# A decoder layer on eight cores: activations turned by transfers instead of by TensorE, with the output weight scaled in unit 0

**Profiler page.** The page is one execution under the profiler, slowest core; times in us unless marked ns, Lnnn a source line. Parts: engine busy times, 40 slices in busy tenths (PEclk is TensorE's granted clock), DMA queues, the critical chain, the costliest instruction groups (busy, mean ns, idle before and its releaser), DMA issues.

```text
span 2614.6 us, 43856 instructions; the slowest of 8 cores (2604.5 to 2614.6 us)
## 1 busy us (share of the span) xinstructions
PE 2517.9 (96%) x15089; PEld 1353.2 (52%) x15089; DVE 1194.1 (46%) x2083; ACT 887.6 (34%) x1408; POOL 377.6 (14%) x553
## 2 busy tenths in 40 slices
PE   6999999999978899999999999999999999999997
PEld 4757575666643444444444544544544544544573
DVE  1242423333243453654654654644744644654624
ACT  2112121111114234454354354354364363353220
POOL 1010101011030010210310301301301301301201
PEclk9999999999988999999999999999999999999999
DMA  9959664546588964465444544444355344444431
GB/s 192 156 135 154 171 81 85 81 65 113 82 253 178 238 199 154 138 189 197 143 141 137 146 147 141 134 165 154 105 163 168 105 154 154 121 164 133 158 106 57
DMA packets 121860, 376.29 MB, mean 144 GB/s; under 512 B 18688, under 2 KB 37248, under 8 KB 118528
## 3 DMA queue, kind: packets, MB, share of 16 engines
q1 hardware_dynamic: 90368, 276.78, 33.2%
q0 software_dynamic: 31280, 96.71, 21.4%
HBM read 360.70 MB, written 95.68 MB: 175 GB/s over the span
## 4 chain that ended last, share of the span: by engine, by line
PE 89%; DMA 3%; DVE 2%; SPq 2%; issue 1%; ACT 1%; POOL 0%; POOLq 0%; ACTq 0%; DVEq 0%
PE ps L471 24%; PE ps L475 24%; PE ps L486 23%; PE ps L517 5%; PE ps L657 4%; PE ps L528 4%; PE ps L461 2%; DMA row<-xin 1%; DMA xs<-xin 1%; PE ps L588 1%; DVE lf L1212 1%; DMA S0f<-st_in 1%; PE ps L618 1%; PE ps L617 1%; SPq L1788 1%
## 5 line engine op out<-in xcount | busy, mean ns | idle before, releaser
L471 PE MATMUL ps<-Xu,ring 128*128 128x512 bf16 x1584 | 379.6, 383 | 13.6 <-DMA ring<-scr_w13a 8.6
L475 PE MATMUL ps<-Xu,ring 128*128 128x512 bf16 x1584 | 376.1, 380 | 0.0
L486 PE MATMUL ps<-Wbig,hT 128*128 128x512 bf16 x1584 | 353.4, 379 | 0.0
L1172 DVE TENSOR_TENSOR hT<-tg,ps 128x512 bf16<-128x512 f32 x198 | 136.0, 687 | 338.7 <-PE ps L475 281.6
L486 PE MATMUL ps<-Wbig,hTp 128*128 128x512 bf16 x1320 | 289.1, 379 | 0.0
L475 PE MATMUL ps<-Xp,W13R 128*128 128x320 bf16 x1760 | 276.1, 300 | 0.2 <-issue 0.2
L471 PE MATMUL ps<-Xp,W13R 128*128 128x320 bf16 x1760 | 276.1, 300 | 0.0
L1172 DVE TENSOR_TENSOR hTp<-silp,ps 128x320 bf16<-128x320 f32 x220 | 106.9, 488 | 357.7 <-PE ps L475 357.7
L475 PEld LDWEIGHTS ps<-Xu,ring 128*128 128x128 bf16 x1584 | 155.6, 98 | 189.3 <-issue 4.1
L471 PEld LDWEIGHTS ps<-Xu,ring 128*128 128x128 bf16 x1584 | 150.1, 98 | 187.5 <-issue 25.5
L486 PEld LDWEIGHTS ps<-Wbig,hT 128*128 128x128 bf16 x1584 | 151.8, 98 | 170.7
(11 more groups left out here) (175 smaller groups left out, 2506.0 us busy)
## 6 DMA issues: line engine op xcount, KB each, us to landing
ring<-scr_w13b SPq DMA_DIRECT2D x176, 512.0 KB, 3.6
ring<-scr_win SPq DMA_DIRECT2D x92, 512.0 KB, 4.4
ring<-scr_w13a SPq DMA_DIRECT2D x44, 512.0 KB, 4.4
x1d<-row SPq DMA_DIRECT2D x33, 512.0 KB, 4.3
row<-x1d POOLq DMA_DIRECT2D x33, 512.0 KB, 4.5
x2d<-row SPq DMA_DIRECT2D x33, 512.0 KB, 4.9
row<-x2d POOLq DMA_DIRECT2D x33, 512.0 KB, 5.1
y<-row SPq DMA_DIRECT2D x33, 512.0 KB, 4.9
```

The source lines that it names most:

```text
L471: i = e.matmul(P[:, 0:hi - lo], lhsT=W[:, o + kc * 256:o + kc * 256 + 128], rhs=X[:, kc, lo:hi], start=(kc == 0), stop=(kc == 7))
L475: i = e.matmul(P[:, 0:hi - lo], lhsT=W[:, o + kc * 256 + 128:o + kc * 256 + 256], rhs=X[:, kc, lo:hi], start=(kc == 0), stop=(kc == 7))
L486: i = e.matmul(P[:], lhsT=H[:, j, m * 128:(m + 1) * 128], rhs=Wbig[:, j * 1024 + h * 512:j * 1024 + (h + 1) * 512], start=(j == 0), stop=( ...
L1172: e.tensor_tensor(out=dst, in0=bufs[SILB[kg]][:, 0:N], in1=ps[BANK[ku]][:, 0:N], op=ALU.mult).then_inc(v_d.h, v_d.t(ku))
```

**Old kernel.**

- median of 3 runs: 2616.69 us (2616.39 to 2617.05)
- profiled execution: 2616.16 us; span 2614.6 us on the slowest core, granted clock 0.99
- TensorE busy: 2517.9 us (96%)
- VectorE, ScalarE, GpSimd busy: 46%, 34%, 14%
- PE busy, 0 to 65 us / 65 to 130 us: 41.85 / 65.00 us; transfer engines 99% and 97% busy
- PE busy, 780 to 850 us, clock, transfer share: 57.37 us, 0.88, 0.81
- PE busy, 850 to 915 us, clock, transfer share: 54.18 us, 0.92, 0.90
- PE busy, 1200 to 1600 us, transfer share: 395.06 us, 0.45
- PE busy, 2520 to 2615 us: 81.09 us, clock 0.95
- 512-column product with weights from the ring, L517: 896, 196.2 us busy (219 ns each)
- loads of xn, 256 KB each: 32, median 4.8 us from issue to landing
- loads of ring from scr_w13b, 512 KB each: 176, median 3.6 us
- waits of PE in unit 0: 8.6 us for a ring piece, 8.5 us for S0b, 5.5 us for hq

**Reference program.**

```python
# per layer; D_MODEL 1024, D_FF 2816, window 128, 8 attention heads on 2 kv heads of 64,
# 4 HGRN heads of 128x128, chunks of 64
x = LN1(ALPHA*x + 0.5*swiglu(x, ffn1_w13, ffn1_w2))
qa, ka, va, hq, hf, hi, hg = split(x @ w_in)
oa = rms_norm(sliding_window_attention(qa, ka, va, sinks))      # ALiBi, window 128
f  = lb + (1-lb)*sigmoid(hf)
oh, S = hgrn2(silu(hq), 1-f, hi, log f, S0)                     # chunked recurrence
oh = rms_norm(oh) * silu(hg)
x = LN2(ALPHA*x + concat(oa, oh) @ w_out)
x = LN3(ALPHA*x + 0.5*swiglu(x, ffn2_w13, ffn2_w2))
# also returned: the new states S and the last 128 key and value rows of each sequence
```

**Modification.**

- x, x1 and x2 are no longer turned on TensorE (but for the five blocks of the first group). GpSimd's queue converts x to bf16 in DRAM (conv_x), and stores each normed row block a second time as bf16 (row_store_b); SP's queue then reads those with transposing transfers straight into Xp and Xu.
- The attention values are formed row-major (vrows), and vaT and its turn are gone.
- In rec_a the products of the four heads stand in two loops instead of one.
- The output weight is scaled in unit 0: eight 512 KB chunks pass through row buffers 0 and 1, and GpSimd writes Wout; the round trip through DRAM is gone.
- The first group starts on three turned blocks; the W13 pieces from the third on wait for the fifth x block, and the lna loads wait for a product.
- The cache copies go from unit 0 to unit 3, the cached keys are loaded in two halves on GpSimd's queue in phase 1, the cached values too, and six sample states are loaded at step 3.

```diff
+    XC = [(640 * k + 512, 640 * k + 1152) for k in range(4)] + [(3072, 3584), (3584, 4096)]
...
-                for m in range(5):
+                for m in range(3):
                     x_tr(("x", 0, m), x0r[m], v_m, ("x0", m), m)
             for j, c in (TAILORD if i == 0 else P1ORD):
-                if j == 0:
+                if i == 0 and (j, c) == (2, 0):
+                    for m in (3, 4):
+                        x_tr(("x", 0, m), x0r[m], v_m, ("x0", m), m)
+                if j == 0 and i == 0:
                     e.wait_ge(a_t.h, a_t["x", i, 2 if c == 0 else 4])
+                elif j == 0 and c == 0:
+                    e.wait_ge(d_xt[i % 2].h, d_xt[i % 2]["x", i, 4])
                 if i == 0 and c == 0:
...
-                x_tr_p1(("x", i + 1, m))
...
+            def vrows(key):
+                R = slotp((u, "kv"))[0]
+                P = dense(key, a_d)
+                for m in range(N // 128):
+                    for kc in range(8):
+                        i = e.matmul(P[:, m * 128:(m + 1) * 128], lhsT=X[:, kc, m * 128:(m + 1) * 128], rhs=R[:, kc * 256 + 128:kc * 256 + 256],
+                                     start=(kc == 0), stop=(kc == 7))
+                i.then_inc(p_d.h, p_d.t(key))
...
-                fm((u, "va"), "kv", 1)
+                vrows((u, "va"))
...
-                    key = ("x", 5 + u, 3) if u < 2 else ("x2", u - 1, 3)
-                    e.wait_ge(a_t.h, a_t[key])
+                    if u < 2:
+                        d = d_xt[(5 + u) % 2]
+                        e.wait_ge(d.h, d["x", 5 + u, 3])
+                    else:
+                        for m in range(4):
+                            e.wait_ge(d_x2t[m].h, d_x2t[m][u - 1])
...
                 e.matmul(ps[YB][:, h * 128:(h + 1) * 128], lhsT=kt[:, h, t0:t0 + 128], rhs=hq[:, h, t0:t0 + 128], start=True, stop=True)
+            for h in range(4):
                 i = e.matmul(ps[YB][64:128, h * 128 + 64:(h + 1) * 128], lhsT=kt[:, h, t0 + 64:t0 + 128], rhs=q1o[:, h, m, :], start=True, stop=True)
             i.then_inc(p_m.h, p_m.t((u, "A", m)))
...
-                for q in range(2):
-                    e.wait_ge(d_wo[q].h, d_wo[q][0])
+                e.wait_ge(g_m.h, g_m["wo", 7])
...
-            e.wait_ge(a_t.h, a_t["x2", 8, 1])
-            c2(0)
-            c2(1)
-            x_tr(("x2", 8, 2), xb0, a_m, ("xc", 8, 2))
-            c2(2)
-            c2(3)
-            x_tr(("x2", 8, 3), xb0, a_m, ("xc", 8, 3))
-            e.wait_ge(a_t.h, a_t["x2", 8, 3])
+            e.wait_ge(d_x2t[4].h, d_x2t[4][8])
+            for m in range(2):
+                e.wait_ge(d_x2t[m].h, d_x2t[m][8])
...
-                copy_d((u, "va"), vaT[:, 0:N], P((u, "va"))[:, 0:N])
+                if u == 0:
+                    e.wait_ge(g_m.h, g_m["ones"])
+                copy_d((u, "va"), Vaug[:, 1:1 + NB, :, 0:64], P((u, "va"))[:, 0:N].rearrange("p (m g d) -> p m g d", m=NB, g=2))
...
+    def has_b(key):
+        return key[0] != "T" and (len(key) == 2 or key[1] == "M" or key[0] < 2)
+
+    def row_store_b(e, key):
+        b = ROWI[key][0]
+        r0 = P1B[key[0]][key[1]] if len(key) == 2 else urow(key[0], key[1], key[2])
+        dst_ = x2b if len(key) == 3 and key[1] == "M" else x1b
+        e.wait_ge(v_r.h, v_r[key, "B"])
+        e.dma_start(out=dst_[r0:r0 + 128, :], in_=row[b][:]).then_inc(d_sb[b].h, d_sb[b].t(key))
...
+        def conv_x(k):
+            a, b = XC[k]
+            if k >= 2:
+                e.wait_ge(d_cx[k % 2].h, d_cx[k % 2][k - 2])
+            e.dma_start(out=xbf[a:b], in_=xin[a:b]).then_inc(d_cx[k % 2].h, d_cx[k % 2].t(k))
...
-                            e.tensor_scalar(out=wob[:, kc * 1024:(kc + 1) * 1024], in0=wofq[kc // 2 % 2][:, kc % 2 * 1024:(kc % 2 + 1) * 1024], scalar1=scl[:, kc:kc + 1],
-                                            scalar2=1.0, op0=ALU.mult, op1=ALU.mult).then_inc(g_m.h, g_m.t(("wob", kc)))
...
                 rstd((i, m))
+                row_store_b(e, (i, m))
+                if i == 4 and m < 2:
+                    e.dma_start(out=ckb[m][:], in_=ck_in[8 * m:8 * m + 8].rearrange("b w f -> w b f")).then_inc(d_ck[m].h, d_ck[m].t(0))
+                if i == 4 and m in (2, 3):
+                    g = m - 2
+                    if g == 0:
+                        e.wait_ge(g_m.h, g_m["cv1"])
+                    else:
+                        e.wait_ge(d_cvl.h, d_cvl[0])
+                    e.dma_start(out=CV[:, :, g, 0:64], in_=cv_in[:, :, g * 64:(g + 1) * 64].rearrange("b w f -> w b f")).then_inc(d_cvl.h, d_cvl.t(g))
...
+            if k == 2:
+                e.wait_ge(d_xs0[4].h, d_xs0[4][0])
...
+        def scale_wo(kc, i):
+            if kc < 4:
+                e.wait_ge(d_sn[kc].h, d_sn[kc][8 + kc])
+            elif kc < 6:
+                e.wait_ge(p_m.h, p_m[0, "scc", 1])
+            else:
+                n = 12 if kc == 6 else 15
+                e.wait_ge(d_sn[n % 8].h, d_sn[n % 8][n])
+            if i == 0:
+                e.wait_ge(d_cst[8].h, d_cst[8][0])
+            e.wait_ge(d_wf[i % 2].h, d_wf[i % 2][i])
+            e.tensor_scalar(out=Wout[:, kc * 1024:(kc + 1) * 1024], in0=row[1 - i % 2][:], scalar1=scl[:, kc:kc + 1], scalar2=1.0, op0=ALU.mult,
+                            op1=ALU.mult).then_inc(g_m.h, g_m.t(("wo", kc)))
+
+        SCALES = {10: (0,), 12: (1,), 15: (2, 3), 16: (4, 5), 17: (6,), 18: (7,)}
...
+                w = who(u, s, 17)
+                if w and w[1] < 3:
+                    row_store_b(e, (w[0], "M", w[1]))
+                if s == 3 and u > 1:
+                    row_store_b(e, (u - 1, "M", 3))
+                if u == 1 and s == 0:
+                    row_store_b(e, (0, "M", 0))
+                w = whof(u, s, 21)
+                if w and w[0] < 2:
+                    row_store_b(e, (w[0], "F", w[1]))
...
+        def load_wf(i):
+            kc = WOK[i]
+            b = 1 - i % 2
+            if i >= 2:
+                e.wait_ge(g_m.h, g_m["wo", WOK[i - 2]])
+            else:
+                pk = (4, 2) if b else (4, 4)
+                e.wait_ge(d_st[b].h, d_st[b][pk])
+                e.wait_ge(d_sb[b].h, d_sb[b][pk])
+                if b == 0:
+                    e.wait_ge(v_m.h, v_m[0, "qd", 3])
+            e.dma_start(out=row[b][:], in_=wout[:, kc * 1024:(kc + 1) * 1024]).then_inc(d_wf[i % 2].h, d_wf[i % 2].t(i))
...
+        e.wait_ge(p_d.h, p_d["P", 0, "g", 10, 0])
...
+        def xt(dst, src_, r0, d, key):
+            e.dma_start_transpose(out=dst, in_=src_[r0:r0 + 128, :]).then_inc(d.h, d.t(key))
+
+        def x_tiles(i):
+            d = d_xt[(i + 1) % 2]
+            e.wait_ge(d_cx[i % 2].h, d_cx[i % 2][i])
+            if i:
+                e.wait_ge(p_d.h, p_d["P", i, "g", 0, 0])
+            for m in range(5 if i < 4 else 4):
+                if i < 4:
+                    xt(Xp[(i + 1) % 2][:, :, m * 128:(m + 1) * 128], xbf, P1B[i + 1][m], d, ("x", i + 1, m))
+                else:
+                    xt(Xu[1][:, :, m * 128:(m + 1) * 128], xbf, urow(0, "F", m), d, ("x", 5, m))
...
+        def x2_tr(u, m):
+            b = ROWI[u, "M", m][0]
+            e.wait_ge(d_sb[b].h, d_sb[b][u, "M", m])
+            if m == 0:
+                e.wait_ge(p_d.h, p_d[u, "hi", 3])
+            dst = Xp[0][:, :, 128 + m * 128:256 + m * 128] if u == 8 else Xu[u % 2][:, :, m * 128:(m + 1) * 128]
+            xt(dst, x2b, urow(u, "M", m), d_x2t[m], u)
+
         for u in range(NU + 1):
-            for s in range(NS if u < NU else 4):
+            for s in range(NS if u < NU else 5):
                 for n in RL.get((u, s), ()):
                     if u or s > 1:
                         ring_load(n)
+                if 18 <= s <= 21:
+                    m = s - 18
+                    if u < 8:
+                        r0 = urow(u + 1, "M", m)
+                        sk = x1key[r0]
+                        if m == 0:
+                            e.wait_ge(p_d.h, p_d[u, "u", 21])
+                        b = ROWI[sk][0]
+                        e.wait_ge(d_sb[b].h, d_sb[b][sk])
+                        xt(Xu[(u + 1) % 2][:, :, m * 128:(m + 1) * 128], x1b, r0, d_x1t[(u + 1) % 2], (u + 1, m))
+                    elif m == 0:
+                        e.wait_ge(d_sb[0].h, d_sb[0][0, "M", 0])
+                        xt(Xp[0][:, :, 0:128], x2b, SB, d_x2t[4], 8)
+                w = {19: (u, 0), 23: (u, 1), 2: (u - 1, 2), 4: (u - 1, 3)}.get(s)
+                if w and 1 <= w[0] < NU:
+                    x2_tr(*w)
+                if u == 0 and 6 <= s <= 9:
+                    m = s - 6
+                    if m == 0:
+                        e.wait_ge(p_d.h, p_d[0, "hi", 0])
+                        e.wait_ge(d_cx[1].h, d_cx[1][5])
+                    xt(Xu[0][:, :, m * 128:(m + 1) * 128], xbf, urow(1, "F", m), d_xt[0], ("x", 6, m))
                 if u == 0 and s == 3:
                     e.wait_ge(p_d.h, p_d[0, "hg", 0])
-                    for n in range(4):
```

(146 more changed lines are left out.)

95 lines of the change are left out of this document (13 added, 82 removed).

**Estimate beforehand.** The prediction took TensorE, busy 96% of the span, as the bound. Savings of 61 (turns), 28 (rec_a), 8 (start) and 10 (unit 0), less 8 (values), 7 (tail) and 10 (small waits), gave 82 us: 2535 us, range 2505 to 2580.

**Outcome.** Change in run time: -0.47%.

The changed kernel took 2609.83 us (median of 20 runs) where the kernel before took 2618.27 us beside it (20 runs). The ratio is 0.9953, 95% interval 0.9938 to 0.9968: faster, clear of the noise but by less than 1%, 12 us of 2617. The two medians are of all 20 executions; the ratio, and the 12 us from it, are of the 14 of each kernel in which no die ran at a lower clock, where the changed kernel's median is 2603.2 us. Forecast were 2535 us, with a range of 2505 to 2580.

The account below looks back on a forecast made before the run.

Parts of the forecast that it names:

- hops: Each x2 block is stored, then turned by a transfer on SP's queue, which also feeds the weight ring; counted as a loss.
- way to the other side: Transposing transfers fill the transfer engines and hold up the weight ring some 12 us per unit: about 2640 us; slower 0.07.
- The turns taken off TensorE: Turns of x, x1, x2 and vaT leave TensorE's stream: 37.3, 20.2 and 3.3 us, together 60.8 us saved.
- The two loops in rec_a: In rec_a, two loops of four like products take about 0.8 us instead of 1.8: 25 to 32 us less.
- The values formed row-major: Per unit, 32 products of 128 columns replace 8 of 512: 5 to 11 us lost over eight units.
- The start: TensorE's 23.2 us wait for x0r shrinks with first products on three blocks and later weights held back: 5 to 10 us saved.
- Unit 0: The 11.8 us wait before its first products eases as GpSimd's scaling and the cache copies leave: 5 to 15 us saved.
- The tail: Block 3 of unit 8 has only four pairs of products to hide behind: 5 to 10 us lost.
- Small waits in the units: Small waits per unit, set against the savings: 5 to 15 us lost.

**Why the prediction was wrong.**

The forecast was 2535 us (2505 to 2580), 82 us faster. Measured were 2609.8 us; by the ratio to the kernel before, 0.9953, that is 12 us faster. The direction was right; the size was not: by the ratios (2535 of 2616.7 us is 0.969) the forecast was 69 us too low.

**The main cause** is a mechanism the sum did not have. The transposing transfers of x in phase 1 run on SP's queue beside the DRAM-to-DRAM conversions on GpSimd's queue (x and the weights to bf16), and the two slow each other: in the longest standstill a 256-byte piece took 0.64 us instead of 0.03. In such stretches TensorE stops in mid-accumulation, for 13 to 55 us in sum on six of eight cores in the profiled run; from each stop over 10 us it goes on 1.4 to 1.5 us after a 16 KB packet of instructions has landed. The slowest core sets the time. The step that failed: the sum counted the transposing transfers only as hops, at the tail and as small waits in the units, and put at nothing what they do to the other traffic of phase 1. Two runs show the cause: with the transposes of the last three groups held until the conversions had landed, and nothing else changed, the kernel took 2552.0 us (ratio 0.9758, 0.9745 to 0.9772), and no standstill was left; with plain transfers of the same bytes in the same 256-byte pieces at the old places it took 2548.4 us, and none was left either. By the ratios (0.9953 with the whole change, 0.9758 with the transposes held) this is 51 of the 69 us. That the stops are late instructions is read from the trace, from which packet landed last before TensorE went on. Why that packet is late, by the engines' order of work or by its request, no run here shows.

The forecast's way to the other side named the right suspect, transposing transfers that fill the transfer engines, and the wrong victim: it had them hold up the weight ring in every unit. In the units they cost little; the 33 transfers of x1 landed in 6.0 us (median), the 28 of x2 in 4.4 us. It was phase 1 and, by the trace, the instructions.

The Trainium skill, "Advanced Engine Details and Errata", section "X-Bar Transpose (TRN2)", says that transposing transfers on this chip are as fast as regular ones. Five blocks alone came in within 9 us at 32 ns a piece here, against 19 ns for a plain one, and beside conversions at up to 640 ns: the measurement decides, and it disagrees. The Trainium skill, "DMA: Bandwidth & Descriptors", section "Rules for kernel authors", says, in a row on transposes that corrupt each other's data, that a transpose next to ordinary DMAs needs nothing. For the time that does not hold here: holding the transposes apart gained 51 us.

**The turns taken off TensorE: 61 us forecast, about 45 by the starts in the trace.** The step that failed is the price: busy time of the group divided by its count (76 ns), which the text ahead of the prediction gives as the cost in the stream. A group's busy time holds the pipelined end of its last product, under which the next group already runs. From start to start a turned block took 0.45 us, 56 ns a piece, and the sums over the trace of one core are 27.6 us for the tiles from xb, 14.8 for those from xn and 2.8 for the values' turn. No run took the turns away alone.

**The two loops in rec_a: 28 us forecast.** The mechanism was right: alternating full and quarter products took 1.23 us a call, two loops of four 0.56 us. The size was off by the same error: 21 us by the spacings, and 14 us (9 to 20) when it was run alone.

**The values formed row-major: 5 to 11 us lost forecast, under 1 us by the starts.** The 256 products of 128 columns in units 1 to 8 also start 56 ns apart, 14.3 us in all, and replace 64 of 512 columns that took 13.8 (216 ns each).

**The start: 5 to 10 us won forecast, 3.6 lost.** The first product did come at 20.6 us instead of 28.7 us. But TensorE then waited 3 to 9 us for W2 on all cores and 3 to 5 us for W13 on six, and group 1 began at 179.1 us instead of 175.5. The step that failed is that a later wait in the same stream of weights took the gain back. With the hold on the weights taken out, group 1 began at 172.1 us and the first product was as early (20.3 us): the hold lost 7 us there, and the early first product does not need it. Whether the start on three blocks or the later lna loads brought it, no run separates.

**Phase 1 after its start: a loss the sum did not have.** From group 1 to group 4, 15 turned blocks are gone, 6.8 us by their starts. With the transposes held the stretch took 435.2 us against 436.2 before, so about 1 us was won; TensorE waits there 1 to 7 us, mostly for VectorE's hTp, where it waited for nothing before. With plain transfers it took 430.9 us.

**Unit 0: 5 to 15 us forecast, more came.** With the transposes held, group 4 up to the feed-forward of unit 0 took 166.5 us (median of the cores) instead of 178.8, and from there to unit 1 172.8 us instead of 194.5: 34 us less. The 13 turned blocks that left these stretches are worth 6 us of it, an estimate from 0.45 us a block. The rest is waits and the clock after them: TensorE's waits there fell from 36 to 15 us (medians of the cores), and the mean granted clock rose from 0.95 to 0.98 of 2.4 GHz. Which part of the change in unit 0 brought it, no run here separates.

**The tail: 5 to 10 us lost forecast.** TensorE waits 8.2 us there for the last x2 blocks, and the tail took 165.9 us instead of 159.5 us. Right.

**Small waits in the units: 5 to 15 us forecast.** Units 1 to 7 together took 1281 us with the transposes held, 1320 before: 5.6 us less a unit, where the spacings promise 3.6 for eight blocks, 0.3 for the values' turn and 2.7 for four calls of rec_a, 6.6 in all. About 1 us a unit was given back. Right.

With the transposes held the kernel was 63 us faster than before by the ratio (68 us by the medians of the cores, 2610.0 to 2542.1 us), and the forecast's 2535 us would have been 17 us off. That it would have come so near is partly luck: the turns (16 us), rec_a (7 or more), the start (some 10) and phase 1 (6) fell short of the sum, and unit 0 (some 18) and the values (7) made up for more than half of it.

**What to carry to other kernels.**

Take the price of a short matmul from the spacing of starts in a timeline, not from the busy time of its group, above all in groups of four or eight. When transfers are moved or made transposing, look at what else is in flight on the other queues at that moment, and at the instruction queue: here an idle TensorE with no releaser, in mid-accumulation, that goes on just after one instruction packet pointed to late code. And look at all eight cores before believing a median: a cause that strikes cores at random shows in the slowest one nearly in full.

**What was not expected of the hardware.**

- Transposing transfers and DRAM-to-DRAM conversions slow each other: four or five blocks of 256 KB each took 6 to 9 us apart, and four took 112 us together (657 to 769 us on the slowest core of the kernel after), where four plain ones took 49 to 54 us beside the same conversions. A conversion of w13b landed in 20.5 us (median) beside transposing transfers, in 10.9 us apart from them and in 12.2 us beside plain ones.
- TensorE stopped for up to 41.8 us in the kernel after, and 51.1 us in the run without the hold. In both runs each stop over 10 us ended 1.3 to 1.7 us after a 16 KB packet of instructions had landed, and all such packets together took only 0.4% of the transfer engines' time in the kernel after.
- Full products and products into half of the partitions that alternate start about 150 ns apart; in a row the full ones start 56 ns apart (core 3, before and after).
